# Filling a broadcast table in memory with one transfer from an eight-partition tile, instead of a row copy and a memory-to-memory broadcast

## What was changed

`row_scratch`, its transfer, and the wait for it go. One transfer of GpSimd's queue reads the tile `bias_rows` with a step of zero over the 128 copies and writes `bias_scratch` directly. The bytes written and their places are the same, as are the semaphore `bias_out` and all its waiters. The order of dimensions of the transfer becomes head (8), copy (128), number (655); it was copy, head, number.

```diff
@@ two_block_program
-        row_scratch = nc.dram_tensor("row_scratch", (QH, ROWL), F32, kind="Internal").ap()
         scratch = nc.dram_tensor("bias_scratch", (P, QH, ROWL), F32, kind="Internal").ap()
@@ GpSimd's program
             pool.wait_ge(sem("bias_rows"), 1)
-            pool.dma_start(row_scratch[:, 0:REL], brow[:, 0:REL]).then_inc(sem("rows_out"), 16)
-            pool.wait_ge(sem("rows_out"), 16)
-            pool.dma_start(scratch[:, :, 0:REL], row_scratch[:, 0:REL].unsqueeze(0).to_broadcast([P, QH, REL])).then_inc(
-                sem("bias_out"), 16)
+            pool.dma_start(scratch.rearrange("p h n -> h p n")[:, :, 0:REL],
+                           brow[:, 0:REL].unsqueeze(1).to_broadcast([QH, P, REL])).then_inc(sem("bias_out"), 16)
             s0, q0 = SUMS["n2"]
```

## The program it belongs to

```python
def rel_bucket(rel): ...            # distance -> one of 32 buckets
# dsa_attention
bias = table[rel_bucket(idx - qpos[None, :, None])]
# diff_attention
bias = table[rel_bucket(pos[None, :] - qpos[:, None])].transpose(2, 0, 1)
```

## Where the time went without the edit

| | before |
|---|---|
| time, median of 3 runs | 2581.21 us (2579.22 to 2590.91) |
| profiled execution: its own time | 2581.21 us |
| profiled execution: span from first to last instruction | 2578.3 us |
| TensorE, matmul | 2417.6 us busy (94%) |
| TensorE, weight loads | 2152.8 us busy (83%) |
| VectorE | 1387.5 us busy (54%) |
| ScalarE | 1056.4 us busy (41%) |
| GpSimd | 397.1 us busy (15%) |
| mean granted TensorE clock | 0.963 of full speed |

### Profiler output for the unedited kernel

One profiled execution on the slowest core, in us unless ns is written; L12 is line 12 of the kernel. 1 busy time (PEld: TensorE's weight loads), 2 busy tenths in 40 slices (PEclk: granted clock), 3 DMA queues, 4 the chain that ended last, 5 costly groups with the idle time before them and its releaser, 6 DMA issues.

```text
span 2578.3 us, 41214 instructions
## 1 busy us (share of the span) xinstructions
PE 2417.6 (94%) x15423; PEld 2152.8 (83%) x15423; DVE 1387.5 (54%) x2081; ACT 1056.4 (41%) x1893; POOL 397.1 (15%) x350
## 2 busy tenths in 40 slices
PE   5899888999899999998989999999999979999998
PEld 4678766888689889886868999999878859999987
DVE  5886566423456335457753666643333444766631
ACT  5545655332444324323444433332455553333322
POOL 0000335431230010010120311100100001211100
PEclk8998989999999999998999999999999979999999
DMA  7473322333233343342201333333422112233332
GB/s 274 138 220 99 89 67 58 94 94 92 80 93 97 94 127 98 98 116 61 59 22 38 94 89 89 89 92 90 116 64 65 48 50 66 83 89 89 87 98 92
DMA packets 409256, 238.33 MB, mean 92 GB/s; under 512 B 11211, under 2 KB 400174, under 8 KB 409158
## 3 DMA queue, kind: packets, MB, share of 16 engines
q1 hardware_dynamic: 400325, 202.24, 28.1%
q0 software_dynamic: 8224, 32.61, 3.7%
q10 hardware_dynamic: 608, 2.16, 0.2%
HBM read 234.53 MB, written 5.00 MB: 93 GB/s over the span
## 4 chain that ended last, share of the span: by engine, by line
PE 81%; DVE 7%; ACT 5%; issue 3%; DMA 3%; POOL 0%; SPq 0%; DVEq 0%; POOLq 0%; ACTq 0%
PE PS L504 61%; PE PS L1975 5%; PE PS L1762 3%; DMA w_raw<-in_w_in_dram 1%; DVE ada_acc L614 1%; PE PS L1717 1%; PE PS L2011 1%; PE PS L1777 1%; ACT w_hi L425 1%; PE PS L2047 1%; PE PS L1841 1%; PE PS L1877 1%; PE PS L2049 1%; DVE z L2267 1%; DMA w_ada<-in_w_ada_dram 1%
## 5 line engine op out<-in xcount | busy, mean ns | idle before, releaser
L431 DVE TENSOR_TENSOR w_lo<-w_raw,w_hi 128x1024 fp32r<-128x1024 f32 (+1 forms) x368 | 477.5, 1298 | 642.5 <-ACT w_hi L425 641.6
L504 PE MATMUL PS<-op_hi,w_hi 128*128 128x264 f32 (+4 forms) x2456 | 608.8, 311 | 22.4 <-DVE w_lo L431 11.9
L504 PE MATMUL PS<-op_lo,w_hi 128*128 128x264 f32 (+4 forms) x2456 | 605.4, 310 | 0.0
L504 PE MATMUL PS<-op_hi,w_lo 128*128 128x264 f32 (+4 forms) x2456 | 602.9, 309 | 0.0
L425 ACT ACTIVATE w_hi<-w_raw 128x1024 fp32r<-128x1024 f32 (+1 forms) x368 | 381.1, 1036 | 292.7 <-PE PS L504 252.7
L504 PEld LDWEIGHTS PS<-op_hi,w_hi 128*128 128x128 f32 (+1 forms) x2456 | 399.9, 189 | 56.5 <-DVE w_lo L431 11.5
L504 PEld LDWEIGHTS PS<-op_hi,w_lo 128*128 128x128 f32 (+1 forms) x2456 | 399.2, 189 | 24.6 <-issue 0.8
L504 PEld LDWEIGHTS PS<-op_lo,w_hi 128*128 128x128 f32 (+1 forms) x2456 | 398.9, 189 | 23.2 <-issue 1.1
L504 PE MATMUL PS<-ff_hi,w_lo 128*128 128x512 f32 (+1 forms) x784 | 240.3, 343 | 0.0
L504 PE MATMUL PS<-ff_hi,w_hi 128*128 128x512 f32 (+1 forms) x784 | 239.9, 342 | 0.0
L504 PE MATMUL PS<-ff_lo,w_hi 128*128 128x512 f32 (+1 forms) x784 | 239.9, 342 | 0.0
(11 more groups left out here) (474 smaller groups left out, 3871.4 us busy)
## 6 DMA issues: line engine op xcount, KB each, us to landing
w_raw<-in_w_up_dram SPq DMA_DIRECT2D x120, 512.0 KB, 3.9
w_raw<-in_w_in_dram SPq DMA_DIRECT2D x64, 512.0 KB, 4.1
w_raw<-in_w_down_dram SPq DMA_DIRECT2D x64, 512.0 KB, 4.0
w_ada<-in_w_ada_dram POOLq DMA_DIRECT2D x12, 2048.0 KB, 10.3
decay<-sums_scratch SPq DMA_DIRECT2D x16, 512.0 KB, 5.3
w_raw<-in_w_branch_ssd_dram SPq DMA_DIRECT2D x16, 512.0 KB, 3.9
w_raw<-in_w_in_a_dram SPq DMA_DIRECT2D x16, 512.0 KB, 3.8
w_raw<-in_w_kv_b_dram SPq DMA_DIRECT2D x16, 512.0 KB, 3.8
```

Source lines behind the costliest of these rows:

```text
L431: dve.tensor_tensor(wlo[slot][:, 0:ks, :], wraw[slot][:, 0:ks, :], whi[slot][:, 0:ks, :].bitcast(F32), ALU.subtract).then_inc(sem("w_split ...
L504: last = pe.matmul(a[0:l.cols, h, 0:cn], w[slot][:, k, 0:l.cols], x[:, kk, c0:c0 + cn], start=(j == 0 and k == 0 and w is whi and x is l.h ...
```

## Expected

TensorE was taken to bound the kernel, with work for 94% of the span. The profiled 2581.2 us plus 35.3 us for the late load B plus 1 us for the clock gave 2617.5, said as 2617; range 2583 to 2636.

## Timing with the edit

Run time went up by 1.6%.

The changed kernel takes 2622.76 us (median of 4 runs, 2621.37 to 2630.18), against 2581.86 us for the kernel before on the same chip (median of 4, 2579.22 to 2590.91). The ratio is 1.0158 (95% interval 1.0127 to 1.019), so the change costs 41 us, somewhere between 33 and 49, or 1.6% of the time. The profiled execution took 2616.88 us with a span of 2615.1 us.

A forecast was written before the change was run, and what follows sets the result against it.

The forecast's parts named there:

- The bound, and where to look: TensorE bounds the kernel; removing the first transfer and GpSimd's wait gains 0; the danger is weight loads held up.
- X: The new table transfer's own duration on the DMA queues, reading 8 neighbouring SBUF partitions: 49 us, between 32 and 67.
- the two readings of L1045's row: Old first transfer from the same 8 partitions: 0.25 us a row gives 32 us, 40 GB/s all together gives 67 us.
- Rival 1: Source no limit, eight engines at full rate, 13.3 us; first load's split 2.4 us late; 2583.5 us; chance 0.12.
- rival 2: The target made the old packets slow and still does: 22.5 us, split 10.7 us late, 2592 us; chance 0.12.
- rival 3: Transfer dealt to all 16 engines at full rate, 6.7 us, both splits in time, no loss: 2581 us; chance 0.11.
- rival 4: A gain: the two weight loads had been costing TensorE time that the shorter chain returns; chance 0.01.
- Turns packet by packet: Table and weight queues alternate packets on each shared engine; the weight packets passing beside the table add 1.8 us.
- B: TensorE's unit at 970.77 us, load issued at 956.2; queued behind the table, its split comes 35.3 us late.
- Load A: Weight load issued at 950.0 us for TensorE's unit at 965.05; caught after some 96 packets, stopping TensorE 34.7 us.
- From X to TensorE: How the table's hold on weight loads becomes TensorE's stop: 35.3 us late at the second load.
- The clock: After the stop TensorE's granted clock falls: some 2 us of work lost, mostly inside the second wait, so +1 us.

The follow-up runs named there:

- e1: Changed kernel with head h's row on partition 4h instead of h: 2582.49 us, ratio 1.0013 to the kernel before.
- e4: Changed kernel with its transfer in eight pieces of 16 copies, one at the old place, seven behind norm steps 10.9 us apart: 2580.38 us, ratio 1.0002.
- e2: Changed kernel with head h's row on partition 8h instead of h: 2594.85 us, ratio 1.0053 to the kernel before.
- e3: Changed kernel with its transfer as two of 64 copies each, issued one right behind the other: 2622.37 us, ratio 1.0168.
- e5: Changed kernel with its transfer issued from ScalarE's queue, behind its two copies, instead of GpSimd's: 2617.53 us, ratio 1.0138.
- e6: Changed kernel with its transfer issued 100 us later, behind GpSimd's first norm step in down1: 2631.85 us, ratio 1.0203.

## Afterwards

### Why the prediction was right, and where its steps missed

- **The bound, and where to look.** Right. The removed transfer and wait gave nothing back; in e1 and e4, where the hold does next to no harm, the time is that of before (1.0013 and 1.0002).
- **The source is slow, X = 49 us.** Right: 512 packets at 0.80 us on eight engines are 51 us, with the table landing in 55.4 us where I said some 53. By the rows alone, that it came so close is luck: the two readings of L1045's row (32 and 67 us) were far apart, and no row of before chose the middle. e1, e2 and e3 show the mechanism: packet time follows the place of the eight rows and the number of engines that pull on them, and eight neighbouring partitions give 1.5 to 1.6 MB in 30 us whatever pulls on them. Rival 1 (full rate) falls with the 0.80 us, rival 2 (the target) with e1, rival 3 (sixteen engines at full rate) with the share of a half and with e3, and rival 4 (a gain) with e1 and e4.
- **Turns packet by packet.** Right where both queues run (292 to 292), but that is not from the start. From 954.5 to 962.9 us q1 sent 1,040 packets, as many as the halves of B's load and of the next on the eight free engines, and from 962.9 to 967.9 not one, though B had been issued at 953.6. The kernel before had shown such a silence already: of the 457 packets against 75 in the earlier trace rows, q1's 75 all come after 961 us. It did not matter for B, which ends just behind the table either way.
- **Load A is caught.** Wrong. I let the table's packets start 1.2 us after the issue, as L1045's did, when A would have sent about 96 of its packets. They start at 950.4 us, 3.2 us after the issue, when A had sent 736 of 1,040, and over 500 of the first 546 up to 951.8 us are small ones below 512 bytes. So A landed in 4.3 us and was not late. The stop of 34.7 us for A and 0.7 us for B is in truth one stop of 37.6 us for B. The end is nearly the same because B's load ends with the table in both. Two stops, with A caught, appear in e5 (30.1 and 5.0 us). Why the start took 3.2 us here stays open; in e6, 100 us later, it took 1.8 us.
- **From X to TensorE.** I had 35.3 us; it is 37.6. The table's large packets run from 950.5 to 1001.7 us, 51.2 us where I had 50.7, so the hold was right and the later start, by some 2 us, makes the difference.
- **The clock.** I gave it 1 us, since I let most of it fall into B's wait. Without that second wait it costs the whole 2.5 us.
- **The sum.** 2617 us forecast. The profiled execution took 2616.9, but it starts 2.6 us ahead; by the stretch the loss is 39.9 us where I had 36.3, and by the medians 40.9. So the agreement to a tenth is luck. The start of the table (+2 us) and the clock (+1.5 us) are the terms that I had too small. The median of 2622.8 us lies within the stated range.

### What to carry to other kernels

A transfer that nobody waits for is not free: it holds the DMA engines, and the critical stream's loads queue behind it. Ask how long its longest unbroken hold is and how early the caught load was before. If eight rows are to be broadcast out of SBUF, put them on partitions four apart within 32 (0.21 us for a packet against 0.80 us for neighbours), or send them in pieces shorter than the slack. Neither form beats the kernel before here, as TensorE had nothing to win.

### What the runs showed of the hardware that I had not expected

- A weight load issued behind a running transfer gets nothing on the shared engines for a while, and only then its turn: none from 956.5 to 961 us before, where it was issued at 956.2, and in the changed kernel none until 967.9 us, where it was issued at 953.6. Why the silence is so long stays open; it was not tried.
- The same transfer is cut into packets of 5,240 bytes (two rows, 0.80 us each) from GpSimd's queue and 2,620 bytes (0.39 us each) from ScalarE's, at the same rate.
- Packets of 5,240 bytes in the old memory-to-memory broadcast took 0.352 us, in e1's they took 0.21 us. So a packet from spread rows of SBUF is shorter than one from DRAM where all engines read the same 21 KB over and over; yet on eight engines instead of sixteen the transfer lands no sooner (18.7 us against 2.0 + 14.6).
